# Sixteen gate/up pairs in a row as seven products, with one low part moved from GpSimd to VectorE

## The edit

`SUM_PAIRS` becomes all of 4 to 19, so that pairs 7, 11 and 15 of each of the four feed-forward parts go by seven products too (their weight blocks are laid out on the host in the order that this takes). The low part of the third group of two plain blocks in such a unit (`A22`) leaves GpSimd, which is left with four instructions per unit, and joins VectorE's instruction, which grows from four blocks to six. At the start of every one of the eight stages of the hybrid layers ScalarE rounds the fifth unit before the last slice of the activations (k = 7) in place of after it.

```diff
-SUM_PAIRS = (4, 5, 6, 8, 9, 10, 12, 13, 14, 16, 17, 18, 19)
+SUM_PAIRS = tuple(range(4, 20))
...
@@ sum_part (GpSimd)
                 pool.tensor_tensor(s[:, S2], s[:, S1], w[:, A11], ALU.subtract).then_inc(*done("w_added", (u, 2)))
-                pool.tensor_tensor(wlo[:, i, A22], w[:, A22], whi[:, i, A22].bitcast(F32), ALU.subtract)
                 pool.wait_ge(*after("w_added", (u, 2)))
...
@@ norm_in (ScalarE)
                     if k == 5:
                         high_parts(units_to(q) + SLOTS + 1)
+                    if k == KT - 1:
+                        high_parts(units_to(q) + SLOTS + 2)
...
@@ whole_low (VectorE)
-                                v.tensor_tensor(wlo[:, i, 0:4], raw[:, i, 0:4], whi[:, i, 0:4].bitcast(F32), ALU.subtract)\
+                                v.tensor_tensor(wlo[:, i, 0:6], raw[:, i, 0:6], whi[:, i, 0:6].bitcast(F32), ALU.subtract)\
                                     .then_inc(*done("whole_low", u))
```

## The program it belongs to

```python
D_MODEL, SEQ, D_FF, DEPTH_2 = 1024, 512, 2816, 2

def swiglu(x, w_gu, w_down):
    gate, up = jnp.split(x @ w_gu, 2, axis=-1)
    return (jax.nn.silu(gate) * up) @ w_down

def hybrid_layer(h, p_i, ...):
    h = h + 0.5 * rmsnorm_2(swiglu(rmsnorm_2(h, norm_g[0]), ffn1_gu, ffn1_down), norm_g[1])
    ...
    h = h + 0.5 * rmsnorm_2(swiglu(rmsnorm_2(h, norm_g[4]), ffn2_gu, ffn2_down), norm_g[5])
    ...
```

## The kernel as it stood

| | before |
|---|---|
| time, median of 3 | 2597.73 us (2596.14 to 2598.71) |
| the profiled execution, its own time | 2597.01 us |
| its span | 2595.2 us |
| granted TensorE clock, mean | 0.997 of full speed |
| TensorE busy | 2538.1 us (98%) |
| VectorE busy | 1509.1 us (58%) |
| ScalarE busy | 1111.1 us (43%) |
| GpSimd busy | 1496.5 us (58%) |
| chain that ended last: TensorE / issue / GpSimd | 49% / 25% / 21% |

### One profiled run, no edit

How to read it: one execution, slowest core, us unless ns; L and a number is a source line. 1 busy time by engine, 2 the same in 40 slices (tenths; PEclk the granted TensorE clock), 3 DMA queues, 4 the chain that set the end, 5 groups by cost and what they waited for, 6 DMA issues and landing times.

```text
span 2595.2 us, 37635 instructions
## 1 busy us (share of the span) xinstructions
PE 2538.1 (98%) x14236; PEld 2129.0 (82%) x14236; DVE 1509.1 (58%) x2181; ACT 1111.1 (43%) x1674; POOL 1496.5 (58%) x1736
## 2 busy tenths in 40 slices
PE   7999999999999999999999999999999999999997
PEld 3888777678998877778998887999887777999886
DVE  7888667537675058737665047667128656667125
ACT  6323323535344244445344246435234465435234
POOL 1334377557886544138886545988544315988543
PEclk9999999999999999999999999999999999999999
DMA  7112111222323222012323222223222102233221
GB/s 299 72 61 94 52 45 41 81 98 90 106 98 106 97 88 74 33 66 90 106 98 106 95 101 79 104 103 106 97 89 80 66 33 76 105 106 106 98 98 73
DMA packets 63843, 234.59 MB, mean 90 GB/s; under 512 B 7360, under 2 KB 8000, under 8 KB 63168
## 3 DMA queue, kind: packets, MB, share of 16 engines
q1 hardware_dynamic: 61616, 223.06, 24.5%
q10 hardware_dynamic: 2064, 9.26, 0.9%
HBM read 230.00 MB, written 2.10 MB: 89 GB/s over the span
## 4 chain that ended last, share of the span: by engine, by line
PE 49%; issue 25%; POOL 21%; DVE 3%; ACT 1%; DMA 1%; POOLq 0%; SPq 0%; ACTq 0%; DVEq 0%
POOL wlo L495 18%; PE banks L2185 6%; PE banks L2175 6%; PE banks L2176 6%; PE banks L2204 5%; PE banks L2206 5%; PE banks L2205 5%; PE banks L2607 2%; PE banks L2613 2%; PE banks L2608 2%; POOL w_sums L512 1%; PE banks L2727 1%; PE banks L2676 1%; PE banks L2678 1%; PE banks L2677 1%
## 5 line engine op out<-in xcount | busy, mean ns | idle before, releaser
L495 POOL TENSOR_TENSOR wlo<-raw,whi 128x256 fp32r<-128x256 f32 x1168 | 921.1, 823 | 978.0 <-ACT whi L606 977.8
L606 ACT ACTIVATE whi<-raw 128x1024 fp32r<-128x1024 f32 (+1 forms) x396 | 393.6, 999 | 400.1 <-PE banks L2185 252.6
L2175 PE MATMUL banks<-xhi,whi 128*128 128x512 f32 x1088 | 429.2, 395 | 4.4 <-POOL wlo L495 2.3
L2176 PE MATMUL banks<-xhi,wlo 128*128 128x512 f32 x1088 | 423.9, 390 | 0.0
L2185 PE MATMUL banks<-xlo,whi 128*128 128x512 f32 x1120 | 409.3, 393 | 2.2 <-DVE xlo L1274 2.2
L1238 DVE TENSOR_TENSOR sq_sum<-sq_sum,tmp 128x512 f32<-128x512 f32 x52 | 36.8, 708 | 428.4 <-ACT tmp L638 428.4
L2185 PE MATMUL banks<-act_lo,whi 128*128 128x512 f32 x704 | 273.9, 389 | 0.0
L2185 PEld LDWEIGHTS banks<-xlo,whi 128*128 128x128 f32 x1120 | 209.6, 188 | 50.8 <-issue 3.8
L2175 PEld LDWEIGHTS banks<-xhi,whi 128*128 128x128 f32 x1088 | 204.3, 188 | 51.7 <-issue 5.7
L2176 PEld LDWEIGHTS banks<-xhi,wlo 128*128 128x128 f32 x1088 | 204.4, 188 | 43.1 <-issue 1.9
L1988 DVE TENSOR_TENSOR w_sums_lo<-w_sums,w_sums_hi 128x1024 fp32r<-128x1024 f32 x104 | 151.8, 1459 | 108.6 <-ACT w_sums_hi L617 108.6
(11 more groups left out here) (498 smaller groups left out, 6033.3 us busy)
## 6 DMA issues: line engine op xcount, KB each, us to landing
raw<-in_stream SPq DMA_DIRECT2D x396, 512.0 KB, 3.2
ada_raw<-in_stream SPq DMA_DIRECT2D x24, 512.0 KB, 7.0
h<-in_x ACTq DMA_DIRECT2D x2, 2048.0 KB, 9.0
out<-h SPq DMA_DIRECT2D x4, 512.0 KB, 2.6
ctx_raw<-in_ctx ACTq DMA_DIRECT2D x1, 1024.0 KB, 13.8
dft_t<-in_dft_t ACTq DMA_DIRECT2D x1, 1024.0 KB, 4.8
ple_raw<-in_ple ACTq DMA_DIRECT2D x2, 512.0 KB, 3.2
mixpar<-in_mixpar ACTq DMA_DIRECT2D x2, 384.0 KB, 3.9
```

Source lines behind the costliest of these rows:

```text
L495: piece = pool.tensor_tensor(wlo[:, i, s], raw[:, i, s], whi[:, i, s].bitcast(F32), ALU.subtract)
L606: act.activation(whi[:, u % SLOTS, used], raw[:, u % SLOTS, used], ACT.Copy)\
L2175: pe.matmul(acc[acc_of[t]][:], whi[:, u % SLOTS, i], x_h, start=(k == 0), stop=False, skip_group_check=split)
L2176: pe.matmul(acc[acc_of[t]][:], wlo[:, u % SLOTS, i], x_h, start=False, stop=False, skip_group_check=split)
```

## Measured

New time over old: 1.0139, so slower.

| | before | after |
|---|---|---|
| time, median | 2597.22 us (4 runs) | 2634.12 us (4 runs) |
| the profiled execution, its own time / its span | 2597.01 / 2595.2 us | 2633.56 / 2631.8 us |
| ratio, 95% interval | | 1.0139 [1.0127, 1.0152] |
| TensorE busy | 2538.1 us | 2546.2 us |
| VectorE busy | 1509.1 us | 1643.3 us |

The kernel became 36.9 us slower, at the same granted clock (0.997). GpSimd's total is the same as before, but the two totals don't compare like with like: one instruction in five was taken from it in every seven-product unit, and twelve more pairs now have their sums formed there.

A forecast was written before the change was run, and what follows sets the result against it. TensorE was taken to set the time, the other engines delivering in time. From 2597.22 us, 9.7 us for twelve converted pairs and 0 to 2 us for the earlier rounding gave 2587.5 us, range 2584.5 to 2592.0.

The forecast's parts named there:

- What TensorE would gain: In the feed-forward parts, each pair converted to seven products gives back 0.81 us; twelve pairs take 9.7 us off the path.
- VectorE's load: Per seven-product pair, VectorE's longer instruction adds 0.8 us to 8.88, making 9.7 of 10.07 us: full, but inside.
- GpSimd's load: Per seven-product pair, GpSimd loses two pieces of 0.87 us and falls from 9.54 and 8.83 to about 7.5 us.
- No lasting stall: Over sixteen pairs VectorE may run behind by parts of a microsecond; its low parts are needed a few microseconds later.
- The other side as it was named: VectorE, in order with waits on ScalarE, needs 10.5 us per pair; 64 pairs cost 27.5 us, about 2615; slower: chance 0.05.
- The earlier rounding of the fifth unit: At the stage starts, ScalarE's earlier rounding is worth between nothing and 2 us, as TensorE hardly waits there.

## Looking back

### Why the prediction was wrong

The prediction was 2587.5 us, faster with a chance of 0.85; the kernel took 2634.12 us.

**The main cause.** Weights come in units of eight blocks, two units to a pair. In a long run of seven-product pairs the pace is set by a ring of waits (a chain that closes on itself) through ScalarE, GpSimd and VectorE, 11.07 us around, against 10.07 us that TensorE needs for such a pair. One link (rounding the next unit) stands in ScalarE's order behind a silu that waits, through VectorE's merge of the seven products, for the sums of weight blocks of the unit rounded one pair earlier. The number that shows it: with the rounding put ahead of the silu, and every instruction kept, the kernel took 2587.55 us, 46.6 us less; with VectorE's low part of the sums taken out of the middle of the merge instead, it took 2589.41 us. Two cuts of one ring, on two engines, and each alone gives the loss back. Its size follows from the trace: twelve periods of 11.07 us in each of four parts, 1.0 us too long each, 48 us. Measured over a whole run of sixteen, between two merges that wait for TensorE, it is 162.80 us against 151.20 us with the ring cut, 46.4 us in the four parts.

**What TensorE would gain** (0.81 us per converted pair, twelve pairs, 9.7 us): right in the mechanism, and near in size. With the ring cut on ScalarE the time was 10.0 us below that of the kernel before (2587.55 against 2597.57), with the ring cut on VectorE 8.2 us (2589.41).

**VectorE's load** (9.7 us of a pair's 10.07, full but inside): right. It was busy 9.42 us per pair in the changed kernel, and with the ring cut on ScalarE 9.58 us in a 10.08 us period, with no hole on TensorE.

**GpSimd's load** (7.5 us after the piece of 0.87 us was taken away, twice per pair): mis-sized, and not the cause. It was 9.05 us per pair in the changed kernel, and 8.21 and 7.90 us with the ring cut on ScalarE and on VectorE. Each piece was priced at 0.87 us; with sixteen pairs in a row and the two pieces of a pair put back on GpSimd, it was busy 9.83 us, so they were worth 0.39 us each there. GpSimd's instructions change their length with what runs beside them: alone each takes 0.74 us, and beside VectorE instructions that read two SBUF tiles they took up to 1.72 us. The Trainium skill, "SBUF — State Buffer", section "Who interferes with whom", says that a VectorE instruction with two SBUF inputs contends with a GpSimd instruction that reads SBUF. The traces agree: 1.72 us beside such an instruction, 0.74 us beside ones with an input in PSUM.

**"No lasting stall"**: this is the step that failed. It said that VectorE would run behind by parts of a microsecond at most, as its low parts are needed a few microseconds later. It compared each engine's busy time with the period, found all of them inside, and took TensorE's pace for granted. The runs showed a stall that lasted: TensorE stood 0.77 us in every period for VectorE's low part of the sums, as the ring took 11.07 us. Busy times say nothing of a ring: here no engine but TensorE was busy more than 85% (9.42 of 11.07 us), and the pace was still lost, as the latencies of three engines stood one behind the other. The Trainium skill, "Perfetto Trace Analysis", section "Identifying the Most-Contended Engine", advises optimizing the engine with the highest occupancy first. Here that was TensorE, 10.46 of 11.07 us, and the cure took no work off it or off any other engine: it changed an order on ScalarE or VectorE.

**The other side as it was named** (VectorE, in order and with waits on ScalarE, at 10.5 us per pair, 2615 us): near in kind, wrong in size and in scope. The wait on ScalarE in the middle of the merge was one link of it, but the period was 11.07 us and the time 2634.12 us, and exchanging two instructions on ScalarE, with VectorE's order untouched, cured it.

**What the ring looked like before the change.** It was to be seen. In the kernel before, ScalarE's timeline has two roundings (`whi`), each behind the silu (L1163) of one pair, in pairs that follow one another:

```profile
723.21 0.60 ACT L1163 ACTIVATE banks<-tmp 128x512 f32<-128x512 f32 x1 [3.25 <-DVE tmp L2031]
723.75 0.83 ACT L606 ACTIVATE whi<-raw 128x768 fp32r<-128x768 f32 x1
...
734.35 0.60 ACT L1163 ACTIVATE banks<-tmp 128x512 f32<-128x512 f32 x1 [3.22 <-DVE tmp L2031]
734.89 1.05 ACT L606 ACTIVATE whi<-raw 128x1024 fp32r<-128x1024 f32 x1
...
741.12 0.60 ACT L1163 ACTIVATE banks<-tmp 128x512 f32<-128x512 f32 x1 [2.17 <-DVE tmp L2031]
```

They are 734.89 - 723.75 = 11.14 us apart: the ring was already slower than TensorE. The next silu came after 6.77 us, as the unit needed then was of a plain pair, which has no sums to round. So the ring caught up at every plain pair, and TensorE, which takes 10.88 us for one, did not stand still for it; that the units in flight covered the few slow periods is read from this and was not tested by itself. The change removed the pairs in which the ring recovered. With these plain pairs put back alone the time was 2596.68 us, that of the kernel before.

**The earlier rounding of the fifth unit** (0 to 2 us): it was not run by itself. Together with the moved piece, in thirteen pairs, it changed the time by less than the measurement resolves (ratio 0.9997, interval 0.9987 to 1.0006).

### What to carry to other kernels

Before a pattern that runs three times is made to run sixteen times, follow one item from engine to engine in the trace until the same instruction comes again, and compare that distance with the period wanted; the sum of busy times doesn't show it. Where it is longer, look for two instructions that stand one behind the other only by an engine's order, and exchange them: here that was worth 46.6 us and cost no work. Here runs of three and four such pairs between easier ones cost nothing (2596.68 us), and sixteen in a row cost 47 us per kernel.

### What the runs showed of the hardware

Work moved from GpSimd to VectorE shortened GpSimd's stretches by less than the work itself. With sixteen pairs in a row, the unit on the ring took 5.31 us with four instructions and 5.35 us with five; the other unit of the pair took 3.94 us (713.61 to 717.55) and 4.51 us (715.42 to 719.93). In thirteen pairs, the kernel with the piece on VectorE had GpSimd busy 1450.5 us against 1496.5 us before, 0.44 us less for each of 104 units. GpSimd's timeline in the changed kernel shows what one of them takes beside different neighbours (start us, duration us):

```profile
714.31 0.74 POOL L510 TENSOR_TENSOR w_sums<-raw 128x256 f32<-128x256 f32 x1
715.01 1.72 POOL L512 TENSOR_TENSOR w_sums<-w_sums,raw 128x256 f32<-128x256 f32 x1
716.81 0.74 POOL L514 TENSOR_TENSOR w_sums<-raw,w_sums 128x256 f32<-128x256 f32 x1
```

All three have the same shape. The middle one ran beside VectorE's low part of the sums (714.77 to 716.13, both inputs in SBUF) and took 1.72 us; the first began while VectorE was idle, and the last ran beside VectorE instructions with an input in PSUM, and took 0.74 us each. That the shared port is what stretches them was not isolated by a run. As an estimate from these rows, four instructions at the unstretched distance of 0.70 us would make GpSimd's link 2.8 us in place of 5.34, and the ring 8.5 us, less than TensorE's 10.07 us; no run shows it. If the estimate holds, the stretching is part of why the ring was long enough to bind; with the ring cut in VectorE's order the same unit still took GpSimd 5.08 us, and the loss was gone. The Trainium skill, "Perfetto Trace Analysis", section "Optimizing Scalar/DVE Operations", warns that offloading between GpSimd and VectorE "might not help", because the two share an SBUF read port. Here it helped GpSimd by about half of the work moved, 0.39 to 0.44 us per unit, and gave the kernel nothing with thirteen pairs (ratio 0.9997).
